# Down projection of a SwiGLU layer: three row groups with the sample rows inside, in place of two halves and samples apart

## What was changed

The streamed rows go in three groups of 384, 384 and 288 columns; the last is 256 prompt rows and the 32 sample rows, which are split into high part and rest like the others. `sample_down`, its evictions and its tile are gone. There are 144 units in place of 96, and the down weights are read three times. Three output tiles follow in the stream of the second group, three in that of the third, and three behind the last product; the row buffers and the split operands lie at new addresses.

```diff
-NU = 2 * KT * 6
-POSTS = (0, 1, 2, 3, 8, 4, 5, 6, 7)
-POST_AT = {6 * KT + a: q for q, a in enumerate((2, 3, 4, 5, 8))}
+GROUP_N = (384, 384, 288)
+GROUP_A = (384, 384, 256)
+NU = 3 * KT * 6
+POSTS = tuple(range(9))
+POST_AT = {6 * KT * (g + 1) + a: 3 * g + a - 2 for g in range(2) for a in (2, 3, 4)}
...
                     after(sp, "lo_done", NG + 2 * (n - 4) + 1)
-                    after(sp, "dsmp_done", min(n - 4, 23))
...
-            for n in range(4, 24):
+            for n in range(4, NU // 2):
                 load_down(n)
-                if n >= 6 and n % 2 == 0 and n < 24:
-                    load_next((n - 6) // 2)
-            for n in range(24, 48):
-                load_down(n)
-                if 27 <= n <= 29:
-                    load_rows(n - 27)
-                if 31 <= n <= 34:
-                    store(n - 31)
-                    load_rows(n - 28)
-            store(4)
-            load_rows(7)
-            store(5)
-            load_rows(8)
+                if 6 <= n < 24 and n % 2 == 0:
+                    load_next(1, (n - 6) // 2)
+                if 24 <= n < 27:
+                    load_rows(n - 24)
+                if 30 <= n < 48 and n % 2 == 0:
+                    load_next(2, (n - 30) // 2)
+                if n in (32, 56):
+                    for q in range(3):
+                        store(3 * (n // 24 - 1) + q)
+                    for q in range(3):
+                        load_rows(3 * (n // 24) + q)
...
-                act.activation(a[:, k], held(h, i), ACT.Copy).then_inc(S["ahi_done"], 1)
+                act.activation(a[:, k, 0:GROUP_A[h]], held(h, i), ACT.Copy).then_inc(S["ahi_done"], 1)
+                if h == 2:
+                    after(act, "as_done", PAIRS // 2 - 1)
+                    act.activation(a[:, k, 256:288], a_s[:, 2 * i:2 * i + 2], ACT.Copy).then_inc(S["as_hi_done"], 1)
...
-                    a_hi, a_lo = (a[:, (k0 + k) % 4, :] for a in chunk[(k0 + k) // 4])
+                    a_hi, a_lo = (a[:, (k0 + k) % 4, 0:GROUP_N[h]] for a in chunk[(k0 + k) // 4])
                     for m, (w, a) in enumerate(((ring_hi, a_hi), (ring_hi, a_lo), (ring_lo, a_hi))):
-                        ins = pe.matmul(b[:], w[:, n % RING, k, :], a, start=(c == 0 and k == 0 and m == 0), stop=(c == 5 and k == kt - 1 and m == 2))
+                        ins = pe.matmul(b[:, 0:GROUP_N[h]], w[:, n % RING, k, :], a, start=(c == 0 and k == 0 and m == 0), stop=(c == 5 and k == kt - 1 and m == 2))
...
-            def sample_down(u):
...
-                unit(u)
-                if u % 2 and u < 6 * KT:
-                    sample_down(u)
-            for q in range(5, 9):
+                unit(u)
+            for q in range(6, 9):
                 post_down(q)
```

More of the change, by code:

```diff
@@ L2583, in held_free @@
         return AT[PAIRS - 1, ("P1", "P6", "P2", "P7", "P5", "P4")[i // 2]]
-    return NG + 6 * (KT - 1) + (0, 0, 1, 1, 2, 2, 3, 3, 4, 5, 5)[i]
+    return NG + 6 * (KT * h - 1) + (0, 0, 1, 1, 2, 2, 3, 3, 4, 5, 5)[i]
 def build_ffn(nc, keep, io, F, begun, ident):
@@ L2624, in build_ffn @@
         st = {k: at("st" + k, [P, 3], GAP + 2 * D + 160 + 32 * n) for n, k in enumerate(("pre", "post"))}
-        held_at_0 = [at(f"held{n}", [P, 2, 512], OTL + 4 * D * n) for n in range(3)]
-        held_at_1 = [at(f"next{n}", [P, 2, 512], o) for n, o in enumerate((OTL, OTL + 4 * D, OTL + 8 * D, HN, TMP, R2 + 8 * D, RAW + 16 * D, 4 * D, 12 * D))]
-        held = lambda h, i: (held_at_1[i] if h else held_at_0[i % 3])[:] if i < 9 else sg[i % 2][:].rearrange("p (e h) n -> p h e n", h=2)[:, h]
+        held_at_0 = [at(f"held{n}", [P, 2, 384], OTL + 4 * D * n) for n in range(3)]
+        held_at_1 = [at(f"next{n}", [P, 2, 384], o) for n, o in enumerate((OTL, OTL + 4 * D, OTL + 8 * D, R2 + 8 * D, RAW + 16 * D, PAN + 12 * D, PAN + 28 * D,
+                                                                           PAN + 44 * D, 8 * D))]
+        in_order = lambda a: a.rearrange("p (e h) n -> p e (h n)", h=2)
+        part = lambda h: slice(384 * h, 384 * h + GROUP_A[h])
+        held = lambda h, i: (held_at_1[i] if h else held_at_0[i % 3])[:, :, 0:GROUP_A[h]] if i < 9 else in_order(sg[i % 2][:])[:, :, part(h)]
         raw_d = [at(f"raw_d{n}", [P, KT, P], o) for n, o in enumerate((R2, R2 + 4 * D, RAW, RAW + 4 * D))]
-        ot_half = [at("ot0", [P, 4, 512], 16 * D), at("ot1", [P, 4, 512], XF)]
+        ot_half = [at("ot0", [P, 4, 384], 16 * D), at("ot1", [P, 4, 384], XF)]
         ot = lambda j: ot_half[j // 4][:, j % 4]
         gain_f = at("gain_f", [P, D], XF + 8 * D)
-        ys = at("ys", [P, D], SHARED + 16 * D)
-        xrow = [at(f"xrow{n}", [P, D], OTL + 4 * D * n) for n in range(3)]
+        xrow = [at(f"xrow{n}", [P, D], o) for n, o in enumerate((SHARED + 16 * D, 12 * D, NEXT + 6 * D))]
         sq_out, scaled = at("sq_out", [P, D], HN), at("scaled", [P, D], TMP)
-        chunk = [form[n] for n in ("A11", "S2", "A12", "S3", "S1", "A22")]
+        chunk_at = ((NEXT, NEXT + 16 * D), (PAN, PAN + 6 * D), (NEXT + 10 * D, NEXT + 26 * D), (PAN + 16 * D, PAN + 22 * D), (PAN + 32 * D, PAN + 38 * D), (0, 3 * D))
+        chunk = [tuple(at(f"a{n}{e}", [P, 4 if n < 5 else 2, 384], o, F32R) for e, o in zip(("hi", "lo"), two)) for n, two in enumerate(chunk_at)]
         bank = [ctx.enter_context(nc.psum_tensor(f"f_bank{n}", [P, 512], F32)) for n in range(4)]
@@ L2652, in build_ffn @@
         fs_done s2_done s4_done fhi_done flo_done hi_done lo_done prod_done t1_done first_done t_done out_done silu1 silu3 am1 am3
-        smp_done y4_done st2_done sgs_done as_done ahi_done alo_done ot_done dsmp_done ys_done""".split()
+        smp_done y4_done st2_done sgs_done as_done ahi_done alo_done as_hi_done as_lo_done ot_done""".split()
         S = {n: sem(n) for n in names}
@@ L2697, in build_ffn @@
         next_split = {}
-        for i in range(PAIRS // 2):
-            next_split.setdefault(held_free(1, i) + 1, []).append(i)
+        for h in (1, 2):
+            for i in range(PAIRS // 2):
+                next_split.setdefault(held_free(h, i) + 1, []).append((h, i))
         def splits(s, split):
@@ L2703, in splits @@
                 split(0, i)
-            for i in next_split.get(s, ()):
-                split(1, i)
+            for h, i in next_split.get(s, ()):
+                split(h, i)
         scope = ExitStack()
@@ L2726, in load_held, with load_next @@
                 sp.wait_ge(a_stored[i % 2], 16 * (i // 2 + 1))
-                sp.dma_start(held(0, i), F["a_rows"][i].rearrange("p (e h) n -> p h e n", h=2)[:, 0]).then_inc(held_full[i % 3], 16)
-            def load_next(i):
-                if i < 3:
+                sp.dma_start(held(0, i), in_order(F["a_rows"][i])[:, :, part(0)]).then_inc(held_full[i % 3], 16)
+            def load_next(h, i):
+                if h == 2:
+                    after(sp, "alo_done", PAIRS // 2 + i)
+                elif i < 3:
                     after(sp, "alo_done", 6 + i)
[L2732 to L2735, removed]
+                elif i == 3:
+                    after(sp, "prod_done", NG - 1)
+                sp.dma_start(held(h, i), in_order(F["a_rows"][i])[:, :, part(h)]).then_inc(next_full[i], 16)
             def load_down(n):
@@ L2752, in load_rows @@
                     sp.wait_ge(y_stored[q % 3], 16 * (q // 3))
-                else:
-                    after(sp, "alo_done", PAIRS // 2 + q)
                 sp.dma_start(xrow[q % 3][:], F["x_rows"][POSTS[q]]).then_inc(xrow_full[q % 3], 16)
@@ L2896, in split @@
                 elif h:
-                    act.wait_ge(next_full[i], 16)
+                    act.wait_ge(next_full[i], 16 * h)
                 else:
@@ L2979, in evict_down @@
                 after(act, "prod_done", NG + 6 * jj + 5)
[L2980 to L2985, removed]
+                if h and j == 0:
+                    after(act, "postT", 3 * h + 2)
+                act.activation(ot(j)[:, 0:GROUP_N[h]], bank[jj % 2][:, 0:GROUP_N[h]], ACT.Copy).then_inc(S["ot_done"], 1)
             def post_down(q):
@@ L3017, in _ @@
                     post_down(POST_AT[u])
-            evict_down(2 * KT - 1)
-            for q in range(5, 9):
+            evict_down(3 * KT - 1)
+            for q in range(6, 9):
                 post_down(q)
@@ L3079, in split @@
                 after(dve, "ahi_done", x)
-                dve.tensor_tensor(b[:, k], held(h, i), a[:, k].bitcast(F32), ALU.subtract).then_inc(S["alo_done"], 1)
+                if h == 2:
+                    after(dve, "as_hi_done", i)
+                    dve.tensor_tensor(b[:, k, 256:288], a_s[:, 2 * i:2 * i + 2], a[:, k, 256:288].bitcast(F32), ALU.subtract).then_inc(S["as_lo_done"], 1)
+                cols = slice(0, GROUP_A[h])
+                dve.tensor_tensor(b[:, k, cols], held(h, i), a[:, k, cols].bitcast(F32), ALU.subtract).then_inc(S["alo_done"], 1)
             def post(t):
@@ L3277, in unit @@
                 after(pe, "alo_done", PAIRS // 2 * h + (k0 + kt - 1) // 2)
```

(12 more changed lines are left out.)

## The computation

```python
hf = rmsnorm(x, p['g_ffn_pre'])
f = (jax.nn.silu(hf @ p['w_gate']) * (hf @ p['w_up'])) @ p['w_down']   # (rows, 2816) @ (2816, 1024)
x = x + rmsnorm(f, p['g_ffn_post'])
```

## The kernel as it stood

| | |
|---|---|
| median of three runs | 1704.0 us (1702.47 to 1704.89) |
| profiled execution, its own time | 1701.12 us |
| its span in the trace | 1699.4 us |
| TensorE busy | 1614.3 us, 95% |
| VectorE busy | 967.2 us, 57% |
| ScalarE busy | 724.3 us, 43% |
| DMA traffic | 200.89 MB, mean 118 GB/s |
| first product of the down projection | 1406.0 us |
| last product of the down projection starts | 1680.13 us |

### Profiler output for the unedited kernel

The page is one execution under the profiler, slowest core; times in us unless marked ns, Lnnn a source line. Parts: engine busy times, 40 slices in busy tenths (PEclk is TensorE's granted clock), DMA queues, the critical chain, the costliest instruction groups (busy, mean ns, idle before and its releaser), DMA issues. The chain is left out here.

```text
span 1699.4 us, 25258 instructions
## 1 busy us (share of the span) xinstructions
PE 1614.3 (95%) x9681; PEld 1363.4 (80%) x9681; DVE 967.2 (57%) x1365; ACT 724.3 (43%) x1410; POOL 261.2 (15%) x331
## 2 busy tenths in 40 slices
PE   7999999998989989999998899999999999999996
PEld 7988888887769989999787677777777777777785
DVE  3578879985654755334357865555555564226323
ACT  4556657665434544333356422222222243225222
POOL 2013324432201122222314100000000000001001
PEclk9999999999989999999999899999999999999998
DMA  6543333333629543453544222222222254434531
GB/s 188 131 111 85 76 112 84 91 111 130 172 77 274 146 137 115 137 154 107 174 127 172 74 75 76 87 75 75 75 75 75 75 167 158 125 122 154 165 96 72
DMA packets 260906, 200.89 MB, mean 118 GB/s; under 512 B 33956, under 2 KB 242960, under 8 KB 259363
## 3 DMA queue, kind: packets, MB, share of 16 engines
q1 hardware_dynamic: 256178, 182.50, 35.9%
q0 software_dynamic: 4608, 16.78, 2.9%
HBM read 173.94 MB, written 26.32 MB: 118 GB/s over the span
## 5 line engine op out<-in xcount | busy, mean ns | idle before, releaser
L980 PE MATMUL bank<-next_hi,panel_hi 128*128 128x384 f32 (+1 forms) x432 | 149.9, 347 | 2.1 <-DVE panel_lo L744 1.3
L3066 DVE TENSOR_TENSOR ring_lo<-f_raw_d,ring_hi 128x512 fp32r<-128x512 f32 (+1 forms) x96 | 61.5, 646 | 157.0 <-ACT ring_hi L2883 157.0
L980 PE MATMUL bank<-next_hi,panel_lo 128*128 128x384 f32 (+1 forms) x432 | 139.7, 323 | 0.0
L980 PE MATMUL bank<-next_lo,panel_hi 128*128 128x384 f32 (+1 forms) x432 | 139.6, 323 | 0.0
L2277 DVE TENSOR_TENSOR panel_lo<-panel_raw,panel_hi 128x1024 fp32r<-128x1024 f32 x62 | 80.9, 1305 | 101.4 <-ACT panel_hi L2168 101.3
L2883 ACT ACTIVATE ring_hi<-f_raw_d 128x512 fp32r<-128x512 f32 (+1 forms) x96 | 57.1, 595 | 160.1 <-PE f_bank L3281 159.2
L2830 POOL TENSOR_SCALAR f_stpost<-f_stpost 128x1 f32<-128x1 f32 x12 | 5.4, 453 | 736.3 <-ACT f_sq_out L2991 733.2
L744 DVE TENSOR_TENSOR panel_lo<-panel_raw,panel_hi 128x1024 fp32r<-128x1024 f32 x65 | 83.6, 1287 | 58.4 <-ACT panel_hi L558 58.2
L2875 ACT ACTIVATE ring_hi<-f_T 128x512 fp32r<-128x512 f32 x88 | 55.5, 630 | 122.1 <-PE f_bank L3243 117.7
L558 ACT ACTIVATE panel_hi<-panel_raw 128x1024 fp32r<-128x1024 f32 x66 | 69.8, 1058 | 68.0 <-PE bank L980 65.2
L2414 PE MATMUL b_bank<-next_hi,panel_hi 128*128 128x384 f32 x256 | 93.4, 365 | 2.3 <-ACT xm L1468 2.3
(11 more groups left out here) (603 smaller groups left out, 4473.8 us busy)
## 6 DMA issues: line engine op xcount, KB each, us to landing
panel_raw<-w_in SPq DMA_DIRECT2D x108, 256.0 KB, 3.3
f_raw_d<-w_down SPq DMA_DIRECT2D x32, 512.0 KB, 3.9
panel_raw<-w_xq SPq DMA_DIRECT2D x24, 512.0 KB, 4.0
panel_raw<-w_xo SPq DMA_DIRECT2D x24, 512.0 KB, 4.2
f_raw<-w_gate SPq DMA_DIRECT2D x11, 1024.0 KB, 5.3
f_raw<-w_up SPq DMA_DIRECT2D x11, 1024.0 KB
a_rows<-f_sg SPq DMA_DIRECT2D x11, 1024.0 KB, 3.9
cross_raw<-cache_mem_k POOLq DMA_DIRECT2D x16, 512.0 KB, 4.8
```

Source lines behind the costliest of these rows:

```text
L980: mm_ = pe.matmul(bank[s2][:, 0:w], a[:, s2, k, :], b[:, k, 0:w], start=(k == 0 and m == 0), stop=(k == KT - 1 and m == 2))
L3066: dve.tensor_tensor(ring_lo[:, s, 0:kt], raw_d[u // 2 % 4][:, kt * (c % 2):kt * (c % 2) + kt], ring_hi[:, s, 0:kt].bitcast(F32), ALU.subtr ...
```

## A guess before measuring

The prediction took TensorE's streaming of columns, and what stands between them, to set the time. The product stage was to lose 10 us and the end 3, 13 us less in sum: 1691 us, range 1686 to 1698.

## On the chip

Faster: a run takes 0.87% less time than it did.

The changed kernel takes 1687.8 us (median of five runs, 1685.2 to 1691.4) against 1704.0 us (five runs, 1699.1 to 1704.9): a ratio of 0.9913, 95% interval 0.9899 to 0.9927. The forecast was 1691 us with a range of 1686 to 1698. The profiled execution has a span of 1683.5 us, 15.9 us less than the one before.

The account below looks back on a forecast made before the run.

Parts of the forecast that it names:

- sample products gone: First half: the sample products, 19 us beyond its other products (142.5 - 123.5), all disappear.
- columns of the groups: Product stage: three groups cost 253.4 us of streaming against about 247 for two halves of 512 columns, about 7 us more.
- transposes in the stream, six tiles for five: Product stage: six output tiles' transposes lie in the stream, 6.5 us, against five in about 5.5 us.
- idle time and slow steps, new less old: Product stage: the second half's 3 us idle stretch goes; 4 us are put for new waits.
- end: Behind the last product: three output tiles remain of four, one each 3 us, so 3 us less.
- The stage: The product stage, all groups of the projection: from 274.6 to about 264.5 us, 10 less.
- Narrow products: Products of 384 and 288 columns: 0.174 and 0.132 us a step, about 0.456 ns a column, not held up by weight loads.
- The old idle time: Second half before the change: an idle stretch of 3 us should go, since reloads of rows come earlier.
- The new waits: Last group: units of 1.6 us are short against some 3 us a tile, so 4 us for new waits.
- The way in which the forecast could have failed: Last group: weights late, 0.7 us on each of 24 loads undoes the gain; more makes about 1709 us; slower, chance 0.03.

## Afterwards

### Why the prediction was right, and where a term was off

**The main cause.** The sample rows had a pass of their own: 176 products that streamed the raw weights past the 32 rows, 0.106 us each. With these products alone taken out of the kernel before, its first half fell from 142.5 to 123.8 us and its time from 1704 to 1685 us. So 18.7 us of TensorE's time were theirs. As 32 more columns of a group whose weights are loaded anyway, the same rows cost 528 x (0.133 - 0.117) = 8.4 us; that is the step at 288 columns against the step with the columns left out. So the change won the 18.7 us and 3.7 us of a shorter end, and gave back 6.7 us for streaming 1056 columns in three groups in place of 1024 in two, and 2.1 us in waits.

**The sum, term by term,** from the first product of the projection on, in the traces:

| | forecast, us | measured, us |
|---|---|---|
| sample products gone | -19 | 142.5 - 123.8 = -18.7 |
| columns of the groups | +7 | 91.6 + 91.6 + 71.1 - 2 x 123.8 = +6.7 |
| transposes in the stream, six tiles for five | +1 | 5.2 - 5.3 = -0.1 |
| idle time and slow steps, new less old | +1 | 3.8 + 1.3 - 3.0 = +2.1 |
| end | -3 | 15.2 - 18.9 = -3.7 |
| sum | -13 | -13.7 |

The 123.8 us are the first half without the sample products, taken for the second half too. The transposes are what is left over: 2 x (94.2 - 91.6) = 5.2 us after, the third group taken like the second, and 132.1 - 123.8 - 3.0 = 5.3 before. The 71.1 us are the last group's 78.8 less 3.8 of pauses, 1.3 of slow steps and 2.6 of transposes. The stage was forecast at about 264.5 us and took 264.6; that the two are so close is luck, since the terms miss by up to 1.1 us each way.

**Narrow products.** The step was read from cross-attention, where products of 384 and 288 columns stood, and not from the duration of one product, which is longer since they overlap. It held: 91.6 us for 528 products of 384 columns is 0.1735 us a step against 0.174 forecast. At 288 columns the step is 0.133 us although the record of a weight load is 0.19 us long. The Trainium skill, page "TensorE: Matmul & The Clock Gate", section "Back-to-back issue gap", says that the spacing in a stream of weight loads and matmuls is set by both, pipelined. The trace agrees on the pipelining, since a load of 0.19 us stays hidden down to a step of 0.117 us; of a share of the load in the step it shows nothing, as the step follows the columns alone, 0.234, 0.174, 0.133 and 0.117 us at 512, 384, 288 and 256.

**The old idle time went as forecast.** The prediction expected the idle stretch of 3 us to go because the reloads of rows come earlier. Timeline of VectorE before, at that stretch:

```profile
1585.60 1.21 DVE L3180 TENSOR_TENSOR f_xrow<-f_xrow,f_scaled 32x1024 f32<-32x1024 f32 x1 [7.45 <-DMA f_xrow<-x_rows]
1586.74 2.48 DVE L3066 TENSOR_TENSOR ring_lo<-f_raw_d,ring_hi 128x512 fp32r<-128x512 f32 x4
```

VectorE stood 7.45 us for a row that was being reloaded, and only then wrote the rests of four units of weights; TensorE went on at 1587.52 us, when the first of them was there. Over the projection VectorE waited 12.3 us for reloads in the kernel before, and not at all in the kernel after.

**The new waits: near in size, by luck, and mostly of another cause.** The prediction set 4 us aside because a tile takes VectorE some 3 us and the units of the last group are 1.6 us. The trace shows 3.8 us of pauses and 1.3 us of slow steps, but VectorE accounts for 1.2 us alone. The other 2.6 us are not the old pause in a new place, whose weights were there and whose row was late; here the weights themselves are late, because three stores and three reloads of output rows, now brought together, stand between two weight loads. With those six transfers spread over the following weight loads, and nothing else changed, the pause vanished, the last group went from 78.8 to 74.7 us and the time to 1682.9 us. The way in which the forecast could have failed, weights late on every load of the last group, happened in one place. Its price, 24 x 0.7 = 16.8 us, undoes the forecast gain of 13 us only if the 4 us set aside for waits count as part of it.

**The end was worth 3.7 us, not 3.** A tile less is 3.0 us. The rest: the last eviction is 288 columns wide and not 512 (0.41 against 0.60 us), and from the last VectorE instruction, which ends at 1680.98 us, to the end of the span it is 2.5 us, against 3.2 us before, where the last store was a full tile.

**What stays open.** The projection began 2.2 us earlier in the profile after, which no term forecast. In five profiled executions of kernels whose earlier stages are the same but for the first splits it began anywhere from 1403.7 to 1410.9 us. About 0.7 us is accounted for, a wait of TensorE on VectorE just ahead of the projection that was 1.0 us in both profiles of the old structure and 0.3 us in all three of the new. The first operands that VectorE splits there are a quarter narrower now, which would do it, but that is argued and not tried. The rest stays open; it lies within what two profiles of the same structure differ by (1405.9 and 1410.9 us before the change; 1403.7 to 1405.5 after it). The change of 16.2 us in the medians is 2.5 us more than the 13.7 us of the projection and its end. The earlier start would make up most of it, if the profiled executions stand for the others, which isn't shown. So most of the 3 us by which the time came out under the forecast of 1691 us is no term's merit or fault.

### What to carry to other kernels

A handful of rows that goes through a large weight matrix in a pass of its own pays for every weight tile again; put beside the other rows as more columns it pays by the column, and here that was 8.4 us against 18.7. When the columns then no longer fit the widest product, read the step from start to start at the new width in a stage that already has it, before fearing the weight loads. And look at what stands between two weight loads in the transfer queue: a burst of stores and reloads that cost TensorE nothing in units of 2.1 us cost it a pause, and a slow start behind it, in units of 1.6 us.

### What the runs showed of the hardware

A pause of TensorE cost more than its length, but not always. Busy time of the kernel after around its pause (TensorE's granted clock is the third number from the end):

```profile
1612.00:1620.00 8.00, 8.00 (x62) 8.00 (x61) 1.81 (x3) 1.55 (x3) 0.00 (x0) 1.00 0.95 313
1620.00:1622.90 2.90, 0.33 (x3) 0.10 (x2) 0.77 (x2) 1.15 (x2) 0.00 (x0) 0.93 1.14 286
1622.90:1626.00 3.10, 3.08 (x13) 3.10 (x14) 1.91 (x3) 1.45 (x3) 0.00 (x0) 0.52 0.96 262
```

After 8 us of unbroken products at clock 1.00, TensorE paused for 2.6 us; behind the pause the clock is 0.52 and the step 0.24 us in place of 0.133, so twelve products cost 12 x 0.107 = 1.3 us more. That is 1.2 GHz in place of 2.4. In the kernel before a pause of 2.96 us had no such effect, and in the same kernel without its sample products one of 2.98 us did: six products at 0.43 us in place of 0.23. With the sample columns left out of the kernel after, one of 4.40 us did too: some twelve products at 0.21 us in place of 0.117. So the length of the pause alone doesn't tell whether the clock falls.

The Trainium skill, page "TensorE: Matmul & The Clock Gate", section "What's actually happening", says that the clock has two states, half and full, and falls to half when the engine has been idle. The trace agrees on the two states, by the steps of 0.24 and 0.133 us, and each of the three falls told above came behind an idle stretch, though the one of 2.96 us brought none.

In the 8 us that end at the pause the transfers moved 313 GB/s and took 95% of the DMA engines' time, against 182 GB/s and 60% over the second group. The weight load behind the six transfers was issued 7.7 us after the load before it, and it and the next two full-size loads took 7.5 us in the median to land, against 3.9 us over the whole program. So the weights were both issued late and slow to land; no run tells how much of the pause is due to either.
